# Softmax weights normalised inside their turning product, and four loads of work moved, in a two-layer diffusion backbone

### Which function is being tuned?

```python
def gqa(q, k, v):
    s = jnp.einsum('bqkgd,bskd->bkgqs', qg, k, preferred_element_type=jnp.float32) * (HEAD_DIM ** -0.5)
    p = jax.nn.softmax(s, axis=-1).astype(v.dtype)
    o = jnp.einsum('bkgqs,bskd->bqkgd', p, v)

def mixer(...):
    q, k, v, u = jnp.split(h_lat @ w_in, cuts, axis=-1)
    ...
    a_lat = blocked_gqa(q, k_all, v_all)          # latents read latents and context: 512 keys
    c_lat = conformer_conv(u, w_dw, b_dw, ln_g, ln_b)
    o_lat = jnp.concatenate([a_lat, c_lat], axis=-1) @ w_out
    ...
    a_ctx = gqa(qc, kc, vc)                       # layer 0 only: context reads context, 256 keys
```

### Which lines change?

The probabilities are no longer scaled. VectorE multiplies the identity with the column of inverse sums (128 columns), and TensorE multiplies the unscaled probabilities (as weights) with this diagonal, which turns and scales them at once. Of every four turned tiles (two pairs of two heads), VectorE copies the fourth out of PSUM and ScalarE the other three. In layer 1 four rests, and in layer 0 four, leave their places before and between the pairs: three stand now after the last pair, ahead of the LayerNorm's reciprocal, and one two steps later. The last weight unit of the last expert arrives in two transfers, even rows and odd rows, and the products with the odd rows wait for the second. The semaphore of the gated units is shared by both layers, which makes room for a new one.

```diff
+        inverse_sums = [scr[:, o + 1792 + i * P:o + 1792 + (i + 1) * P] for i in range(4)]
 ...
+                        if g == NG - 1 and u == ROW_UNITS[j] - 1:
+                            even_odd = rows_[f0:f0 + 256, :].rearrange("(p q) n -> p q n", q=2)
+                            load(v, unit_row(v)[:, 0:D], even_odd[:, 0, :])
+                            sp.dma_start(unit_row(v)[:, D:2 * D], even_odd[:, 1, :]).then_inc(c_in, 16)
+                            continue
 ...
+                def turned_by_key(units):
+                    pe.wait_ge(m["pt_ready"], units - units // 4)
+                    if units >= 4:
+                        pe.wait_ge(m["pt_fourth"], 8 * l + units // 4)
 ...
                             for kt in range(nk):
-                                i = pe.transpose(bank[4 + hh][:, kt * P:(kt + 1) * P],
-                                                 prob[2 * (p % 2) + hh][:, kt * P:(kt + 1) * P], ident)
+                                i = mm(bank[4 + hh][:, kt * P:(kt + 1) * P],
+                                       prob[2 * (p % 2) + hh][:, kt * P:(kt + 1) * P],
+                                       inverse_sums[2 * (p % 2) + hh], start=True, stop=True)
                             i.then_inc(m["pt_mm"], 1)
 ...
+                    if g == NG - 1 and u == ROW_UNITS[j] - 1 and i_ == 1:
+                        pe.wait_ge(c_in, 32 + 16 * (r + 1))
 ...
-                        for hh in range(2):
+                        for hh in range(2 - p % 2):
                             act.wait_ge(m["pt_mm"], 2 * p + hh + 1)
                             f(probT[2 * (p % 2) + hh][:, 0:n], bank[4 + hh][:, 0:n], ACT.Copy).then_inc(m["pt_ready"], 1)
 ...
-                    if l == 1 and st == 4:
-                        mixer_rest(1, IN_TILES)
 ...
+                def fourth_unit(p):
+                    n = TT - U[p][2] * P
+                    if p >= 2:
+                        dve.wait_ge(m["pv_mm"], 16 * l + p - 1)
+                    dve.wait_ge(m["pt_mm"], 2 * p + 2)
+                    dve.tensor_copy(probT[3][:, 0:n], bank[5][:, 0:n]).then_inc(m["pt_fourth"], 1)
 ...
+                    if st >= 2 and st % 2:
+                        fourth_unit(st - 2)
 ...
-                    if l == 1 and 3 <= st < 6:
-                        mixer_rest(1, IN_TILES + st - 2)
 ...
-                    if l == 0 and st in (8, 9, 10, 11):
-                        mixer_rest(0, IN_TILES + st - 8)
 ...
-                            pr = prob[2 * ((st - 1) % 2) + hh][:, 0:n]
-                            ts(pr, pr, att[:, 96 + u:97 + u], None, ALU.mult).then_inc(m["prob_ready"], 1)
+                            if u >= 4:
+                                dve.wait_ge(m["pt_mm"], u - 3)
+                            ts(inverse_sums[u % 4], ident, att[:, 96 + u:97 + u], None,
+                               ALU.mult).then_inc(m["prob_ready"], 1)
+                fourth_unit(len(U) - 1)
+                for j in range(3):
+                    mixer_rest(l, IN_TILES + j)
                 dve.wait_ge(m["root"], 3)
                 dve.reciprocal(rstd[0:TQ // 4, 0:P], rstd[0:TQ // 4, 0:P]).then_inc(norm_inv, 1)
                 x_rest(l, KT + 2)
                 x_rest(l, KT + 3)
+                mixer_rest(l, IN_TILES + 3)
```

More of the change, by code:

```diff
@@ L306, in backbone @@
                  "qk_sq", "qk_raw", "qk_stat", "roped",
-                 "glu",
                  "conv_step", "exp_done", "prob_ready", "pt_mm", "pt_ready",
@@ L312, in backbone @@
                                  "u_sig", "sc_mm", "nb_ready", "pv_mm", "mix_ready", "qk_norm", "qk_rot", "cd_ready", "cd_mm",
-                                 "centred", "ln_sq", "ln_scaled", "scaled2", "h2_ready", "key_inv", "key_spread"]}
+                                 "centred", "ln_sq", "ln_scaled", "scaled2", "h2_ready", "key_inv", "key_spread", "glu", "pt_fourth"]}
         L = [{n: sem(f"{n}_{l}") for n in names} | once for l in range(2)]
@@ L840, in conv_taps @@
                         c, k = DIAGONALS[n]
-                        pe.wait_ge(m["glu"], c + 1)
+                        pe.wait_ge(m["glu"], NC * l + c + 1)
                         pe.wait_ge(m["cd_ready"], n + 1)
@@ L874, in _ @@
                         c, half = divmod(w, 2)
-                        pe.wait_ge(m["glu"], c - 1)
+                        pe.wait_ge(m["glu"], NC * l + c - 1)
                         split_tile(w, bank[2 * half + c % 2], TT)
@@ L917, in _ @@
                         else:
-                            pe.wait_ge(m["glu"], 3 + i_)
+                            pe.wait_ge(m["glu"], NC * l + 3 + i_)
                         split_tile(V_TILE + 1 + i_, bank[i_ % 2], T)
@@ L1021, in _ @@
                             else:
-                                pe.wait_ge(m["pt_ready"], 2 * p + hh - 1)
+                                turned_by_key(2 * p + hh - 1)
                             for kt in range(nk):
-                                i = pe.transpose(bank[4 + hh][:, kt * P:(kt + 1) * P],
-                                                 prob[2 * (p % 2) + hh][:, kt * P:(kt + 1) * P], ident)
+                                i = mm(bank[4 + hh][:, kt * P:(kt + 1) * P],
+                                       prob[2 * (p % 2) + hh][:, kt * P:(kt + 1) * P],
+                                       inverse_sums[2 * (p % 2) + hh], start=True, stop=True)
                             i.then_inc(m["pt_mm"], 1)
@@ L1046, in _ @@
                         nk = 4 - k0
-                        pe.wait_ge(m["pt_ready"], 2 * p + 2)
+                        turned_by_key(2 * p + 2)
                         if p % 2 == 0 and p:
@@ L1058, in _ @@
                 pe.wait_ge(m["exp_done"], 2 * len(U))
-                pe.wait_ge(m["pt_ready"], 2 * len(U))
+                turned_by_key(2 * len(U))
                 pe.wait_ge(m["o_ready"], len(U) // 2)
@@ L1557, in tap_of_bias @@
                 def tap_of_bias(c):
-                    act.wait_ge(m["glu"], c + 1)
+                    act.wait_ge(m["glu"], NC * l + c + 1)
                     f(acc[c][:, 0:TQ].rearrange("p (s t) -> p s t", s=ns), ypad[:, c, 0:ns, 0:S], ACT.Identity,
@@ L1578, in _ @@
                     if c >= 2:
-                        act.wait_ge(m["glu"], c - 1)
+                        act.wait_ge(m["glu"], NC * l + c - 1)
                     f(tmpA[c % 2][:, 0:TQ], bank[2 + c % 2][:, 0:TQ], ACT.Sigmoid).then_inc(m["u_sig"], 1)
@@ L1622, in _ @@
                         else:
-                            act.wait_ge(m["glu"], 3 + st)
+                            act.wait_ge(m["glu"], NC * l + 3 + st)
                         f(tmpA[st % 2][:, 0:T], bank[st % 2][:, 0:T], ACT.Square).then_inc(m["qk_sq"], 1)
@@ L2131, in _ @@
                     if st:
-                        n = TT - U[st - 1][2] * P
                         for hh in range(2):
```

### Where does the old version spend its time?

How to read it: one execution, slowest core, us unless ns; L and a number is a source line. 1 busy time by engine, 2 the same in 40 slices (tenths; PEclk the granted TensorE clock), 3 DMA queues, 4 the chain that set the end, 5 groups by cost and what they waited for, 6 DMA issues and landing times.

```text
span 1447.8 us, 27480 instructions
## 1 busy us (share of the span) xinstructions
PE 1383.6 (96%) x12111; PEld 829.9 (57%) x12111; DVE 549.1 (38%) x995; ACT 422.1 (29%) x760; POOL 0.2 (0%) x4
## 2 busy tenths in 40 slices
PE   6999889999999999999889999999999999999896
PEld 3788557888888888878768333333333333333331
DVE  3699884522322333377975102111121103011122
ACT  4423485522222223366583211101121111101111
POOL 0000000000000000000000000000000000000000
PEclk8999999999999999999999999999999999999999
DMA  9989903532331142331238999999999999999995
GB/s 352 384 314 331 369 1 117 175 100 75 117 99 46 58 175 88 118 116 59 109 125 341 398 369 410 409 410 410 411 410 410 413 409 410 410 412 408 409 413 228
DMA packets 134749, 391.55 MB, mean 270 GB/s; under 512 B 7104, under 2 KB 38368, under 8 KB 124384
## 3 DMA queue, kind: packets, MB, share of 16 engines
q1 hardware_dynamic: 133792, 388.85, 70.2%
q10 hardware_dynamic: 832, 0.88, 0.2%
HBM read 388.66 MB, written 1.05 MB: 269 GB/s over the span
## 4 chain that ended last, share of the span: by engine, by line
PE 80%; DMA 8%; DVE 6%; SPq 4%; ACT 1%; issue 1%; DVEq 0%; ACTq 0%
PE bank L1302 23%; PE bank L1260 8%; PE bank L1118 5%; PE bank L1117 5%; PE bank L1116 5%; DMA weight_ring<-in_exp_w 5%; PE bank L822 4%; PE bank L824 4%; PE bank L823 4%; DMA weight_ring<-in_w_ada 3%; PE bank L1125 3%; PE bank L1127 3%; PE bank L1126 3%; PE bank L1268 3%; SPq L651 3%; PE bank L766 2%
## 5 line engine op out<-in xcount | busy, mean ns | idle before, releaser
L1302 PE MATMUL bank<-weight_ring,xT 128*32 128x512 f32 (+1 forms) x3296 | 366.1, 561 | 7.0 <-issue 4.8
L1302 PEld LDWEIGHTS bank<-weight_ring,xT 128*32 128x32 f32 x3296 | 112.4, 111 | 207.4 <-issue 206.7
L2393 DVE TENSOR_TENSOR scratch<-scratch,bank 64x512 f32<-64x512 f32 (+1 forms) x60 | 38.4, 639 | 260.9 <-ACT scratch L1769 259.1
L1260 PE MATMUL bank<-weight_ring,scratch 128*32 128x512 f32 x1152 | 136.5, 593 | 0.5 <-DMA weight_ring<-in_exp_w 0.3
L1118 PE MATMUL bank<-slot_halves,slot_halves 128*128 128x512 f32 x336 | 130.7, 389 | 0.0
L1117 PE MATMUL bank<-hT_halves,slot_halves 128*128 128x512 f32 x336 | 130.7, 389 | 0.0
L1116 PE MATMUL bank<-slot_halves 128*128 128x512 f32 x320 | 124.6, 389 | 0.0
L2016 DVE SCALAR_TENSOR_TENSOR weight_ring<-scratch,conv_weights,weight_ring 128x512 f32<-128x512 f32 (+1 forms) x207 | 121.1, 635 | 2.2 <-ACT weight_ring L1560 0.3
L823 PE MATMUL bank<-hT_halves,slot_halves 128*128 128x512 f32 (+1 forms) x336 | 114.9, 342 | 0.0
L822 PE MATMUL bank<-slot_halves,slot_halves 128*128 128x512 f32 (+1 forms) x268 | 98.5, 368 | 1.0 <-DVE hT_halves L1898 1.0
L1902 DVE TENSOR_TENSOR slot_halves<-weight_ring,slot_halves 128x1024 fp32r<-128x1024 f32 x44 | 53.8, 1226 | 107.2 <-ACT slot_halves L1516 107.2
(11 more groups left out here) (325 smaller groups left out, 1816.1 us busy)
## 6 DMA issues: line engine op xcount, KB each, us to landing
weight_ring<-in_exp_w SPq DMA_DIRECT2D x183, 1024.0 KB, 18.6
weight_ring<-in_w_ada SPq DMA_DIRECT2D x24, 2048.0 KB, 14.2
weight_ring<-in_exp_w SPq DMA_DIRECT2D x58, 768.0 KB, 14.8
weight_ring<-in_ffn_w SPq DMA_DIRECT2D x33, 1024.0 KB, 5.5
hT<-in_exp_w SPq DMA_DIRECT2D x22, 1024.0 KB, 18.5
extra_unit<-in_exp_w SPq DMA_DIRECT2D x11, 1024.0 KB, 19.4
weight_ring<-in_w_out SPq DMA_DIRECT2D x4, 2048.0 KB, 11.0
weight_ring<-in_w_in SPq DMA_DIRECT2D x6, 1024.0 KB, 7.9
```

The lines of the kernel that those rows point to most:

```text
L1260: i = mm(bank[6][quarter, :], at01[:, c0:c0 + BLOCK], w2[:, i_, half * 512:(half + 1) * 512], start=(first and i_ == 0), stop=(last and i_ ...
L1302: i = mm(ps[BLOCK * job:BLOCK * (job + 1), 0:cw], gathered_block(e, k, b), w[:, kk, a * cw:(a + 1) * cw], start=(k == 0), stop=(k == KT - 1))
```

### How long did it take before?

| | |
|---|---|
| time, median of 3 (range) | 1452.64 us (1452.42 to 1453.12) |
| profiled execution, its span | 1449.56 us, 1447.8 us |
| busy: PE, DVE, ACT | 1383.6, 549.1, 422.1 us |
| attention of layer 0, of layer 1 (us of the span) | about 162 to 219, about 721 to 754 |
| VectorE idle before the reciprocal that follows the last pair of layer 1 | 4.10 us, up to 754.80 |
| DMA, 40 slices: 830 us to the end | 9 tenths in nearly every slice, about 410 GB/s |

### What happened to the run time?

Run time went up by 1.1%.

| | before | after |
|---|---|---|
| time, median (range; 4 runs each) | 1452.88 us (1452.42 to 1455.79) | 1469.43 us (1467.98 to 1471.63) |
| ratio, with 95% interval | | 1.0110 (1.0096 to 1.0124) |
| profiled execution, its span | 1449.56, 1447.8 us | 1470.49, 1468.7 us |
| busy: PE, DVE, ACT | 1383.6, 549.1, 422.1 us | 1405.6, 549.1, 418.6 us |
| PE records: matmuls | 12111 | 12271 |

The change made the kernel 16.6 us slower.

The account below looks back on a forecast made before the run. TensorE was taken to bound the kernel where the change acts. Terms of +6, about 0, +5, +1.5, -1.1 and -0.9 us were summed to about +10 us, giving 1462 us, range 1456.5 to 1467.

Parts of the forecast that it names:

- 8 x 0.9: Layer 0's eight latent pairs, each about 0.9 us longer on TensorE, written as 7.5 us in the sum.
- A product costs twice the transpose: Turning in latent pairs: eight transposes (1.02 us) become sixteen product records (about 1.9 to 2.0 us), about 0.9 us per pair.
- Layer 0's latent pairs: Layer 0's eight latent pairs: 7.5 us more TensorE work, less some 1.5 us of idle in the first ones, +6 us.
- Layer 0's context pairs: Layer 0's context pairs: 8 x 0.45 us more for TensorE against four rests out of the loop, about 0.
- Layer 1's pairs: Layer 1's eight pairs: +7.5 us, of which about half of the 4.75 us idle takes up 2.5, +5 us.
- the rests (weights minus their rounded halves, made by VectorE) put behind the pairs: Layer 1: three rests (3.4 us) behind a late copy, before the reciprocal that waited 4.10 us, +1.5 us.
- One rest less ahead of layer 1's attention: Chain before layer 1's attention: one rest goes, -1.1 us.
- The last unit in two transfers: End of the kernel: half of the last unit's 1.97 us of products can start before its second transfer lands, -0.9 us.
- Later weights wait for layer 1's attention, so the delay carries to the end.: After layer 1's attention: later weights wait for it, so the delay reaches the end, about +10 us in total.

### Why was the prediction wrong?

The forecast was 1462 us, within 1456.5 to 1467, slower with a chance of 0.89; measured were 1469.43 us. The direction and its reason held. The size did not: +9.4 us were forecast, +16.6 measured in the medians and +20.9 between the profiled executions.

The main cause of the loss is that turning a 128 x 128 block of probabilities by a float32 product with the diagonal takes TensorE two matmul records where the transpose took one. The records of the turning line went from 160 to 320 at the same 273 to 275 ns each, and the turn of a latent pair from 1.02 to 1.98 us of a chain on which TensorE already had no idle time. With nothing but these products put into the kernel before, it took 1468.54 us against 1452.01. With the transposes put back and all else of the change kept, it took 1456.12. (The Trainium skill, page "Perfetto Trace Analysis", section "Transposes", advises to use the transpose for logical transposes and not a standard product, as it skips the arithmetic. These two runs agree: the products in place of the transposes cost 16.5 and 13.3 us for 160 blocks, the gap in the code told below among them.)

Step by step, by the profiled executions. (In the forecast's sum 8 x 0.9 stands as 7.5 where it is 7.2, and its terms add to 10.5 us where 1462 us is 9.4 above the time before; both slips are small against the miss.)

- *A product costs twice the transpose, 0.9 us more for each latent pair.* Right: 0.96 us.
- *Layer 0's latent pairs, +6 us after 1.5 us of idle is taken up.* Too small: +7.83 (26.75 to 34.58 us from the first turn to the first context turn), nearly eight times 0.98. The idle that the sum had subtracted was not there: TensorE was busy for 26.75 of 26.80 us in this stretch before the change. Besides, the first pair's turn runs at the lower clock in both kernels, so it grew by 1.8 us and not by 0.9.
- *Layer 0's context pairs, about 0.* Missed by little: +1.34 us up to the LayerNorm broadcast. TensorE was busy for 22.67 us there where it had been for 19.70, and idle for less.
- *Layer 1's pairs, +5, and the rests (weights minus their rounded halves, made by VectorE) put behind the pairs, ahead of the LayerNorm's reciprocal, +1.5.* Right: +5.28 and +1.51 us. The gap ahead of the LayerNorm products grew from 1.65 to 3.16 us, and with the rests back between the pairs it fell to 0.68 us and the stage by 2.5 us.
- *One rest less ahead of layer 1's attention, -1.1.* The rest is gone from VectorE's chain (6.12 to 4.98 us between two marks on either side of it), but the stage is only 0.16 us shorter: TensorE's half-clock stretch at its start was longer in this execution. With the transposes put back, the stage was 0.8 us shorter than before, and with instructions added at the program's start it was 1.0 us shorter.
- *The last unit in two transfers, -0.9.* Right: from the landing to the end 13.43 us before, 12.52 after.
- *"Later weights wait for layer 1's attention, so the delay carries to the end."* Right: from the first expert products to the last products' start it is 646.5 us before and 646.4 after.

The step that failed most is one that the sum did not have. It took for granted that the stage between the two attentions, which the change does not touch, keeps its length. It grew by 4.02 us. The products are 320 more instructions for TensorE (160 matmuls and 160 weight loads), so the borders of its later code, one every 256 instructions, fall elsewhere and at other times. In a run of 128 products of 30 ns each in the modulation, the border, counted in TensorE's records, stood 33 products in before and was passed without a gap; in the changed kernel it stood 61 products in, and TensorE stood idle for 2.24 us there. Behind the gap the clock was at its lower level for most of the next 4.4 us (granted 0.62 of full speed on average). The stage took 417.65 and 417.66 us in the two kernels with transposes and 421.5 to 421.7 in the three with products and unshifted code. With 144 more instructions at the start of the program the gap moved by 112 instructions and shrank to 1.31 us, no half-clock stretch followed, and the stage took 419.24 us. Why the border cost nothing before stays open; that the fetch of the block was late behind weight transfers is the likely reason, and was not tried.

A second term was absent: the longer gap ahead of layer 1's LayerNorm products cost more than its own length. Behind gaps of 3.16 us the granted clock was 0.70 over the next 5.7 us and the output projection took 33.5 us up to the first expert products; behind gaps of up to 1.65 us it took 32.0 us. So the late rests cost 1.5 us as idle and 1.5 us as lost clock in the profiled execution. With the rests back between the pairs that clock was kept, but it fell over the first expert products instead, and nothing of the 1.5 us was left at the end.

Of the 20.9 us, then, the attention stages make 16.0, of which 14.5 were in the pairs and 1.5 in the gap; the code border 4.0; the lost clock behind the gap 1.5; the other terms, with the gain at the end, -0.6. The medians are 4 us closer than the profiled pair. The runs of the kernel before are spread over 4.7 us by themselves, and which stage differs in them is not seen, as one execution of each kernel was profiled.

### What carries over to other kernels?

Count what an operation is to the engine and not what it is in the program: folding a scale into a transpose saved VectorE 0.4 us a pair and cost TensorE 0.96, on the engine that the window showed at 16.96 of 17.00 us. Work put "late" onto an engine that is idle there must end before what the idle time waited for; three rests of 3.49 us did not fit between the last copy and a root that was ready 0.8 us after they began. And a change that adds instructions to an engine moves all of its later code, so runs of very short instructions elsewhere have to be looked at again, for gaps that end in "issue".

### What was not expected of the hardware?

A gap with no wait in the middle of equal instructions, bound to the position in the code: 2.24 us after 61 products, 1.31 us after 117 when the code was shifted by 144 instructions, none in the two kernels with transposes, though a border falls into the same run there too (33 and 29 products in). And TensorE's clock: it fell to its lower level behind gaps of 3.16 us in three kernels, and in none of the three whose gap at that place was 0.68, 1.53 or 1.65 us; each time this cost 1.5 us of the work that followed. Length of a gap is not all there is to it: with the rests back between the pairs, the clock fell over the first expert products behind idle times of 0.75 and 0.49 us, where the changed kernel had 0.75 and 0.50 us and kept its clock.
